# One stretch of gate products instead of four in the state part of a recurrent block

## The diff under test

- The order of the state part on PE is now: r3, ru, `from_state(0)` (ws first, yq behind it), `key_norm`, `to_state(0)`, one stretch of gate products, `from_state(1)`, `gd_norm`, `to_state(1)`, `gd_sums`, a stretch at the end. r3 no longer follows ru but goes ahead of it, with the event `r3`; ru has an event `ru` that `from_state(0)` waits for besides `uw`. yq has an event that the output products in `to_state` wait for.
- The outputs of rw go to the second half of bank 3 instead of bank 2.
- `FILL` spreads the gate products anew: of those in the state part some move to the first part and the levels.
- ACT: the square of `key_norm`, that of `gd_norm` and the copy `gd["bb"]` go ahead of the `uw` copy (`prep_squares`); the `uw` copy is two of 256 columns instead of one of 512.
- DVE: in blocks 2, 4, 6 and 7 `gated(1)` moves from level 1 to level 0.

```diff
-FILL = {False: ((20, 44, 62), (73, 83, 93, 103, 113), 124, (136, 146, 158, 170, 192)),
-        True: ((20, 44, 62), (74, 86, 96, 108, 118), 128, (138, 146, 156, 168, 192)),
-        "first": ((130, 152, 170), (182, 194, 208, 222, 236), 248, (258, 268, 282, 298, 336)),
-        "full": ((20, 44, 62), (74, 84, 96, 108, 120), 132, (144, 154, 168, 184, 216)),
-        "last": ((20, 44, 62), (74, 84, 96, 108, 118), 124, (134, 142, 154, 170, 184, 200, 216))}
+FILL = {False: ((24, 50, 72), (84, 94, 104, 116, 128), 140, (156, 192)),
+        True: ((24, 50, 72), (84, 94, 104, 116, 126), 138, (154, 192)),
+        "first": ((134, 158, 176), (188, 200, 214, 227, 242), 257, (280, 336)),
+        "full": ((24, 50, 72), (84, 94, 104, 116, 130), 144, (164, 216)),
+        "last": ((24, 50, 72), (84, 94, 104, 116, 128), 140, (156, 180, 200, 216))}
...
-                for nm, off, b_, rhs, key in (("rw", 0, rw, rw["x"], rw["tokVA"][:, 256:512]), ("gd", 256, gd, gd["vb"], gd["kbe"])):
-                    pe.wait_ge(sem("gd_TT"), at("gd_TT", i, 5))
...
+                pe.wait_ge(sem("gd_TT"), at("gd_TT", i, 5))
+                for off, b_, key in ((0, rw, rw["tokVA"][:, 256:512]), (256, gd, gd["kbe"])):
...
                 last.then_inc(done("r3", i), 1)
-                gates(i, FILL_STATE[0])
+                for nm, off, b_, rhs in (("rw", 0, rw, rw["x"]), ("gd", 256, gd, gd["vb"])):
...
+                last.then_inc(done("ru", i), 1)
...
                     if par_ == 0:
                         pe.wait_ge(sem("uw"), at("uw", i))
+                        pe.wait_ge(sem("ru"), at("ru", i))
...
                 from_state(0)
-                gates(i, FILL_STATE[1])
-                to_state(0)
                 if i < NB - 1:
                     key_norm(i + 1)
-                gates(i, FILL_STATE[2])
+                to_state(0)
+                gates(i, FILL_STATE[0])
                 from_state(1)
                 if i < NB - 1:
                     gd_norm(i + 1)
-                gates(i, FILL_STATE[3])
                 to_state(1)
                 if i < NB - 1:
                     gd_sums(i + 1)
-                gates(i, FILL_STATE[4])
+                gates(i, FILL_STATE[1])
 
             output_sums(NB - 1)
-            gates(NB - 1, FILL_STATE[5])
+            gates(NB - 1, FILL_STATE[2])
...
+            def prep_squares(i):
+
+                act.wait_ge(sem("rw_kkr"), at("rw_kkr", i))
+                act.activation(rw["rn"], rw["kkr"], ACT.Square).then_inc(done("rw_sq", i), 1)
+                act.activation(gd["sq"], gd["acc"][:, 0:512], ACT.Square).then_inc(done("gd_sq", i), 1)
...
+                if ahead:
+                    prep_squares(i + 1)
                 act.wait_ge(sem("r3"), at("r3", i))
-                act.activation(uw.rearrange("p (c n) -> p c n", c=2), mbank[:, 0::3, 0:256], ACT.Copy).then_inc(done("uw", i), 1)
+                for n, bank in enumerate((0, 3)):
+                    act.activation(uw[:, n * 256:(n + 1) * 256], mb[bank][:, 0:256], ACT.Copy).then_inc(done("uw", i), 1)
```

## The program it belongs to

```python
def step(state, inp):                       # gated delta rule, one chunk of 64 tokens
    u_i, w_i, qk_i, qd_i, kd_i, cd_i = inp  # u_i, w_i: solutions of a triangular system
    u = u_i - jnp.einsum('bhik,bhkv->bhiv', w_i, state)
    o = jnp.einsum('bhik,bhkv->bhiv', qd_i, state) + jnp.einsum('bhij,bhjv->bhiv', qk_i, u)
    state = state * cd_i[..., None, None] + jnp.einsum('bhjk,bhjv->bhkv', kd_i, u)
    return state, o
...
mixed = sum(jax.nn.sigmoid(h @ w_gate[l, n] + b_gate[l, n]) * (o @ w_branch[l, n])
            for n, o in enumerate(branches))
```

## The kernel as it stood

| what | us |
|---|---|
| median of three executions (lowest to highest) | 1861.43 (1860.88 to 1863.81) |
| the profiled execution | 1861.96 |
| its span, first to last instruction | 1860.1 |
| PE busy in the span | 1817.7 (98%) |
| DVE, ACT, POOL busy | 1130.8, 588.8, 830.8 |
| the eight blocks, from the first sums of block 1 to those of block 6, a block | 72.6 to 72.7 |

### One profiled run, no edit

How to read it: one execution, slowest core, us unless ns; L and a number is a source line. 1 busy time by engine, 2 the same in 40 slices (tenths; PEclk the granted TensorE clock), 3 DMA queues, 4 the chain that set the end, 5 groups by cost and what they waited for, 6 DMA issues and landing times.

```text
span 1860.1 us, 34466 instructions
## 1 busy us (share of the span) xinstructions
PE 1817.7 (98%) x14030; PEld 1456.8 (78%) x14030; DVE 1130.8 (61%) x1706; ACT 588.8 (32%) x957; POOL 830.8 (45%) x954
## 2 busy tenths in 40 slices
PE   6999999999999999999999999999999999999997
PEld 4778777767888888878878788878888888888885
DVE  3855569844555455465544753986666556665656
ACT  4341344353213122222131422543232332233223
POOL 2767556523242233223232747155454455455443
PEclk9999999999999999999999999999999999999999
DMA  9616211224120221230215551011011111111012
GB/s 337 221 48 237 91 56 59 91 91 136 48 92 24 87 95 39 79 102 36 76 55 174 190 215 46 23 46 58 33 68 68 45 45 45 68 45 57 33 68 91
DMA packets 72029, 163.55 MB, mean 88 GB/s; under 512 B 6112, under 2 KB 30816, under 8 KB 71904
## 3 DMA queue, kind: packets, MB, share of 16 engines
q1 hardware_dynamic: 64416, 142.88, 22.2%
q10 hardware_dynamic: 7488, 18.88, 2.7%
HBM read 133.17 MB, written 28.57 MB: 87 GB/s over the span
## 4 chain that ended last, share of the span: by engine, by line
PE 90%; DVE 5%; DMA 1%; issue 1%; ACT 1%; SPq 1%; POOL 1%; ACTq 0%; DVEq 0%; POOLq 0%
PE gbank L778 36%; PE gbank L1335 17%; PE mbank L1436 11%; PE mbank L1119 3%; PE mbank L1335 3%; PE gbank L1259 1%; PE gbank L1319 1%; PE gbank L1349 1%; PE mbank L1349 1%; PE gbank L813 1%; DVE fa L2384 1%; PE gbank L1119 1%; PE mbank L859 1%; PE mbank L1039 1%; PE gbank L880 1%
## 5 line engine op out<-in xcount | busy, mean ns | idle before, releaser
L641 POOL TENSOR_TENSOR w_hi<-w_raw,zero 128x256 fp32r<-128x256 f32 (+1 forms) x260 | 206.3, 823 | 615.1 <-PE gbank L778 594.6
L778 PE MATMUL gbank<-h_hi,w_hi 128*128 128x512 f32 x976 | 392.1, 402 | 0.6 <-POOL w_lo L645 0.6
L778 PE MATMUL gbank<-h_hi,w_lo 128*128 128x512 f32 x976 | 388.9, 398 | 0.0
L778 PE MATMUL gbank<-h_lo,w_hi 128*128 128x512 f32 x976 | 383.8, 393 | 0.0
L691 POOL TENSOR_TENSOR ra<-late,ra 128x256 fp32r<-128x256 f32 x208 | 187.5, 926 | 273.5 <-ACT ra L1924 273.5
L645 POOL TENSOR_TENSOR w_lo<-w_raw,w_hi 128x256 fp32r<-128x256 f32 (+1 forms) x260 | 252.2, 1000 | 5.1
L1436 PE MATMUL mbank<-ffn_a,ra 128*128 128x512 f32 x960 | 221.2, 391 | 3.4 <-POOL ra L691 2.9
L778 PEld LDWEIGHTS gbank<-h_hi,w_hi 128*128 128x128 f32 x976 | 183.4, 188 | 51.9 <-issue 14.2
L778 PEld LDWEIGHTS gbank<-h_hi,w_lo 128*128 128x128 f32 x976 | 183.2, 188 | 40.2 <-issue 0.7
L778 PEld LDWEIGHTS gbank<-h_lo,w_hi 128*128 128x128 f32 x976 | 183.4, 188 | 39.5 <-issue 2.8
L1436 PEld LDWEIGHTS mbank<-ffn_a,ra 128*128 128x128 f32 x960 | 181.2, 189 | 42.0 <-issue 4.2
(11 more groups left out here) (418 smaller groups left out, 2901.8 us busy)
## 6 DMA issues: line engine op xcount, KB each, us to landing
w_raw<-in_w_tail SPq DMA_DIRECT2D x72, 512.0 KB, 3.8
fa<-in_w_ada SPq DMA_DIRECT2D x48, 512.0 KB, 6.6
w_raw<-in_w_in SPq DMA_DIRECT2D x26, 512.0 KB, 4.2
p_scr<-fa ACTq DMA_DIRECT2D x20, 512.0 KB, 2.6
w_raw<-in_w_mix SPq DMA_DIRECT2D x16, 640.0 KB, 4.0
fa<-in_xT SPq DMA_DIRECT2D x16, 512.0 KB, 8.0
w_raw<-in_w_gate SPq DMA_DIRECT2D x16, 512.0 KB, 4.5
sig_scr<-fa ACTq DMA_DIRECT2D x32, 256.0 KB, 2.0
```

What stands on the lines that cost most here:

```text
L641: last = pool.tensor_tensor(hi[:, c], raw[:, c], zero[:, 0:1].to_broadcast([P, w]), ALU.add)
L778: mm = pe.matmul(gb[bank], w, r, start=(q == 0), stop=(q == 3 * ks - 1))
```

## Timing with the edit

The edit hardly moved the run time (+0.39%).

The changed kernel takes **1869.62 us** (median; 1868.23 to 1872.5), the kernel before, measured beside it, 1862.66. The ratio is **1.0039**, with a 95% interval from 1.0030 to 1.0049: about 7 us longer. The profiled execution took 1869.15 us with a span of 1867.4, against 1861.96 and 1860.1.

A forecast was written before the change was run, and what follows sets the result against it. The order of PE's products alone was taken to set a block's time. Waits of 12.0 us lost less 3.2 us gained by switches made 8.8 us longer: 1870.2 us, range 1857.5 to 1876.0 (bounds summed to -3 to +14).

The forecast's parts named there:

- The gain by switches: On PE, fewer trips between gate and small products: 0.32 us gained in each of blocks 0 to 6, 0.96 in block 7.
- Part 1: Ahead of ws in all eight blocks: PE stops 0.35 us for ACT's copy of r3; 2.8 us lost.
- Part 4: Blocks 1, 3 and 5: POOL slows DVE's prep_decayed, PE stops 1.7 us before to_state(1); 5.1 us lost.
- Part 5: Block 0: ACT's gate waits for a mix product inside the state part's stretch; PE stops, 2.5 us lost.
- rival C: PE's clock falls to half behind the four longest stops: 6.8 us lost, 1877.0 us in all; chance 0.08.
- Part 6: Block 7: PE stops 0.6 and 1.0 us for DVE's copies of u; 1.6 us lost.
- Parts 2 and 3: Copies of u before to_state(0) covered by 0.05 us; state between chunks, before from_state(1), covered with 0.8 us to spare.
- The tail behind block 7 is the same.: Behind block 7: the last part stays as it was, listed among the moves at no cost.
- A: Waits stay covered, only switches change: 1858.2 us, or 1853.7 if all 24 trips are gained; chance 0.28.
- B: POOL does not slow prep_decayed; the losses at r3, in block 0 and in block 7 hold: 1865.1 us; chance 0.14.

The follow-up runs named there:

- experiment 6: Changed kernel with gd_sums moved eight gate products into the last stretch in blocks 0 to 6, one switch more: 1871.4 us, ratio 1.0045 to the kernel before.
- experiment 5: Changed kernel with the state's products against chunk 0 waiting only for the first of ACT's two copies of r3: 1868.91 us, ratio 1.0032 to the kernel before.
- experiment 1: Changed kernel with DVE's copy new_values(1) put ahead of prep_decayed (in block 7, ahead of the last subtraction): 1866.77 us, ratio 1.0019 to the kernel before.
- experiment 3: Changed kernel with stretches of blocks 1, 3 and 5 cut at 144, 160, 192, moving POOL's split off prep_decayed: 1867.03 us, ratio 1.0022 to the kernel before.
- experiment 4: Changed kernel with ru put ahead of r3 again, all else as changed: 1873.24 us, ratio 1.0054 to the kernel before.
- Experiment 2: Changed kernel with block 0's last mix gate product put ahead of r3 (258 instead of 257): 1865.99 us, ratio 1.0017 to the kernel before.
- experiment 7: Changed kernel with the edits of experiment 1 and Experiment 2 together: 1863.77 us, ratio 1.0007 to the kernel before.
- experiment 8: Two kernels from experiment 7, block 1's early stretches cut as in the kernel before: last inversion stretch ended at 128, 1873.68 us; at 138, 1864.44 us.

## Looking back

### Why the prediction was right, point by point

The forecast was 1870.2 us, slower; measured were 1869.62. That they lie 0.6 apart is partly luck: the forecast was 8.8 us on a median of 1861.4, and the kernel before took 1862.66 beside the changed one, so that the measured difference is 7.0. The direction and the chain hold; several terms were off and cancel in part.

- **The gain by switches (3.2 us).** In the even blocks gain and the r3 stop together give -0.03; ws starts 0.35 later than T+1.43, so a trip gained about 0.38 by this, 0.43 by experiment 6. Block 7 has +0.61 with stops of 0.35 + 0.51 + 0.35, so it gained about 0.6, not 0.96. The sum is 7 x 0.38 + 0.6 = 3.3. The size was right, with block 7 too high and the others too low. That the norms split the groups again, so that one trip and not three is saved, was right.
- **Part 1, r3 (2.8).** ws starts at T+1.78; T+1.77 was forecast. The size was right by the wrong cause: ACT's copies are done 0.36 ahead of ws, and PE waits for its own ru (experiment 5). The step that failed is that ws could start at T+1.43 but for ACT: r3 is done sooner than reckoned (ru starts at T+0.51, ACT at T+0.76), yet ru's last product ends at T+1.62 (720.40), and ws starts 0.16 behind that.
- **Part 4, POOL and `prep_decayed` (5.1).** The mechanism is shown by experiments 1 and 3, but the size is 3 x 0.86 = 2.6. PE's arrival was right to 0.05. The term was mis-sized in three places: the state is done at T+7.6, not T+7.9; the four operations take 3.47 (726.44 to 729.91), not 3.9; and PE goes on 0.06 after the copy's end (730.63), not 0.21. The 0.21 in the earlier trace rows is no general restart time. At that place it holds: in all eleven profiles the product starts 0.21 to 0.24 behind the end of ACT's gate, for which the code has PE wait, though the view names DVE, done 0.08 to 0.68 before. Behind a DVE operation in the state part it is 0.05 or 0.06, and behind ACT's copies 0.10 (experiment 4).
- **Part 5, block 0 (2.5).** The gate starts at T+5.53 (T = 491.91) against T+5.6, the third exponential ends at T+8.56 against T+8.6. The stop is 1.71 instead of 2.3, since only one of `prep_bonus`'s two operations was slowed (0.42 and 0.72) and the restart is 0.05; the block lost 1.86. The 0.2 ahead of `to_state(1)` didn't come. Experiment 2 shows that the mix product's place is the whole cause of the stop. The price of the clock was in rival C, not here.
- **Part 6, block 7 (1.6).** Two stops of 0.35 and 0.51, 0.86 in all, at the two places that were named, where 0.6 and 1.0 were forecast; the restart explains 0.15 of each.
- **Parts 2 and 3.** The copies of u for chunk 0 and the state between the chunks are covered in blocks 1 to 6, as forecast.
- **"The tail behind block 7 is the same."** The stop in front of the branch products is 1.19 in this profile, 0.94 before the change. PE waits there for ACT's last gate. In the changed kernel an earlier gate on ACT first waits for a store of the one before it (`sig_scr`), which it didn't have to do before the change:

```profile
1039.66 0.69 ACT L1715 ACTIVATE fa<-gbank,par 128x512 f32<-128x512 f32 x1 [3.03 <-DMA sig_scr<-fa]
...
1044.04 0.42 ACT L1825 ACTIVATE ra<-fa 128x256 fp32r<-128x256 f32 x1 [2.05 <-DVE fa L2558]
1044.36 0.67 ACT L1715 ACTIVATE fa<-gbank,par 128x512 f32<-128x512 f32 x1
```

Where that store lands 7.0 to 7.2 us after its issue (here and in experiments 1, 7 and 8), ACT's copy L1825 is still ahead of the last gate when its bank is full, and the stop is 1.12 to 1.34; where it lands after 5.8 to 6.4 us (experiments 2 to 6), the stop is 0.94 to 0.96. Why the store's time differs was not tested.
- **Rivals.** A falls with the waits. B, the port free, gave 1865.1; experiment 3, in which POOL is out of the way of `prep_decayed`, took 1867.03, but in the changed kernel POOL lies on it. C was priced at four falls of 1.7; one such fall came in two of six profiles, and it costs 3.0, because the clock was at 0.50 for some 6.8 us, not 3.4 (experiment 6: windows of 5 us from 505 with a mean of 0.52 and from 510 with 0.80, so 4.8 + 2.0 us at half).
- **Not in the sum:** block 1's stop, 0.6.
- **Readings that were wrong.** The longest entry in PE's list of waits before is 15.2 us, ahead of PE's first product; the 2.9 is the second. And -3 is not the sum of the terms' lower bounds, which is 3.2 less 3.2, that is 0; it is the case with no stop at all.

Measured terms: lost 2.8 + 2.6 + 1.9 + 0.9 + 0.6 = 8.8 where 12.0 was forecast, gained 3.3 where 3.2 was. The net is 5.5 against the 5.7 that the profile has between the first block and the branch products, and some 1 us of clock comes to it on average: 6.5 to 6.7, where the medians differ by 7.0. The forecast was nearer to the median than its terms deserved, since part 4, too large by 2.5, stood in for the clock, block 1 and the higher median of the kernel before.

### What to carry to other kernels

A stretch of long products between groups of small ones is a cover as well as a detour: here the detour cost 0.43 us and the stop that came in its place 0.35 to 0.40, so that the order without it was worth nothing even with the other stops repaired. Before stretches are merged, list for each one which copy on which engine it hides, and where the product lies that another engine waits for (one place too late cost 1.9 us; ten cost 11, with the fall of the clock behind them). When a stop appears, look first at the order on the engine that it waits for: one copy ahead of four operations gave back 2.6 us in three blocks (experiment 1).

### What the runs showed that was not expected

- PE's clock fell to 0.50 in two of six profiles behind a stop of 1.67 to 1.71, in none behind 23 stops of 0.84 to 0.86, and for some 13.6 us behind one of 5.73. It also fell ahead of the blocks, where all kernels are the same, in two of the eleven profiles (at 0.50 from 416.7 to 420.0 in experiment 3), behind four stops of 0.37 to 0.46 that all eleven have. Two profiles with the same stops can differ by 3 us. The Trainium skill (TensorE: Matmul & The Clock Gate, section Why this matters for your kernels) tells to avoid idle gaps between groups of products; here the clock fell in some profiles behind gaps under 2 us, and in others not.
- In the state part PE goes on 0.05 to 0.10 after the end of the DVE or ACT operation that it waits for (504.07 to 504.12, 730.63 to 730.69, 722.40 to 722.50).
- A product that waits for PE's own last products starts 0.16 after their end (720.40 to 720.56), in each block.
- A stop at one place in PE's list of products, with no releaser in the view, that cost block 1 about 0.6 us and is gone where gate products stand there.
